# One packed load for the router's weights and norm columns, and a new order of row folds and first residual, in a two-layer diffusion step

## The edit

The host packs, for each layer, the router's weights (8x20 columns) and the norm's gain and bias as columns (8 each) into one array of 128 partitions. `mix_out` loads it with one transfer, issued in the first block ahead of the output weights, in place of four loads in the second block. The two transposes of the norm rows go. The product that sums the folded columns moves from the end of the first tile into the middle of its first half. On VectorE the row folds move from ahead of the first residual to behind the first tile's statistics, ahead of its `modulate`.

```diff
@@ mix_out, first block
+            packed = at(MLA_OUT + MH // 2 * TOK + 2 * P, KD * NR + 2 * KD)
+            wr, gain_c, bias_c = packed[:, 0:KD * NR].rearrange("p (k n) -> p k n", k=KD), packed[:, KD * NR:KD * NR + KD], packed[:, KD * NR + KD:]
...
                 def _(sp):
+                    sp.dma_start(packed, I["router"][i]).then_inc(router_in, 16)
                     for j in range(2):
...
@@ second block, loads
                     sp.wait_ge(rows_out, 16 * DEPTH)
-                    for n, v in enumerate(("ln1_g", "ln1_b")):
-                        sp.dma_start(rows[0:KD, n, :], I[v][i].rearrange("(k p) -> k p", p=P)).then_inc(rows_in, 16)
-                    sp.dma_start(wr[:, :, 0:G], I["moe_w_group"][i].rearrange("(k p) n -> p k n", p=P)).then_inc(wr_in, 16)
-                    sp.dma_start(wr[:, :, G:NR], I["moe_w_expert"][i].rearrange("(k p) n -> p k n", p=P)).then_inc(wr_in, 16)
                     for c in range(2):
...
@@ second block, TensorE
                     def half_way(t, j):
                         if t == 0 and j == 0:
-                            pe.wait_ge(rows_in, 32)
-                            for n in range(2):
-                                last = T.transpose(bank(7)[:, n * KD:(n + 1) * KD], rows[0:KD, n, :], ident[0:KD, 0:KD])
-                            last.then_inc(rows_t, 1)
+                            pe.wait_ge(sums_done, 1)
+                            T.matmul(bank(7)[:, P:P + 4 * NR], ones, folded.rearrange("p a c n -> p (a c n)"), start=True, stop=True).then_inc(summed, 1)
...
                     def after(t, j):
-                        if t == 0 and j == 1:
-                            pe.wait_ge(sums_done, 1)
-                            T.matmul(bank(7)[:, P:P + 4 * NR], ones, folded.rearrange("p a c n -> p (a c n)"), start=True, stop=True).then_inc(summed, 1)
@@ second block, VectorE
-                    dve.wait_ge(wr_in, 32)
-                    dve.wait_ge(rows_t, 1)
+                    dve.wait_ge(router_in, 16)
...
-                    dve.wait_ge(ln_in, 32)
-                    dve.wait_ge(mod_in, 64)
-                    for c in range(2):
-                        dchain.step(V.tensor_tensor(h2[:, c, :], gb[:, 1, :], sc2[:, c, :], ALU.mult))
-                    dchain.join(dve)
-                    dchain.step(V.tensor_tensor(sh2, sh2, h2, ALU.add))
-                    dchain.step(V.tensor_tensor(sc2, sc2, bc(gb[:, 0, :], 1, 2), ALU.mult))
-                    dchain.join(dve)
                     dve.wait_ge(g1_in, 32)
                     for t in range(NT):
                         residual(t, 0)
...
                         dchain.step(V.scalar_tensor_tensor(shifted[:, t, :], ...
+                        if t == 0:
+                            dve.wait_ge(ln_in, 32)
+                            dve.wait_ge(mod_in, 64)
+                            for c in range(2):
+                                dchain.step(V.tensor_tensor(h2[:, c, :], gb[:, 1, :], sc2[:, c, :], ALU.mult))
+                            dchain.join(dve)
+                            dchain.step(V.tensor_tensor(sh2, sh2, h2, ALU.add))
+                            dchain.step(V.tensor_tensor(sc2, sc2, bc(gb[:, 0, :], 1, 2), ALU.mult))
+                            dchain.join(dve)
                         if t < NT - 1:
                             modulate(t)
```

More of the change, by code:

```diff
@@ L761, in mix_out @@
             HT = kt // 2
+            NR, HP = G + NE, KD // 2
+            router_in = sem(f"{name}_routerin")
+            packed = at(MLA_OUT + MH // 2 * TOK + 2 * P, KD * NR + 2 * KD)
+            wr, gain_c, bias_c = packed[:, 0:KD * NR].rearrange("p (k n) -> p k n", k=KD), packed[:, KD * NR:KD * NR + KD], packed[:, KD * NR + KD:]
             tr, ev_a, ev_d = (sem(f"{name}_{n}") for n in ("tr", "eva", "evd"))
@@ L794, in mix_out @@
             g1, sc2, sh2, gb, h2 = (at(BIG + 2 * D * n, 2, D) for n in range(5))
-            NR, HP = G + NE, KD // 2
-            wr, wc, wt = at(BIG + 10 * D, KD, NR), at(BIG + 10 * D + KD * NR, 2, KD, NR), at(BIG + 10 * D + 3 * KD * NR, 2, KD, NR)
-            rows = at(BIG + 10 * D + KD * NR, 2, P)
+            wc, wt = at(BIG + 10 * D, 2, KD, NR), at(BIG + 10 * D + 2 * KD * NR, 2, KD, NR)
             tmp = at(BIG + 11 * D, 2, BANK)
@@ L834, in mix_out @@
             half, gated, ready, h2_done, stored_h2 = (sem(f"{name}_{n}") for n in ("half", "gated", "ready", "h2", "h2st"))
-            g1_in, ln_in, mod_in, rows_in, wr_in = (sem(f"{name}_{n}") for n in ("g1in", "lnin", "modin", "rowsin", "wrin"))
-            rows_t, wc_done, sums_done, summed, exact_done = (sem(f"{name}_{n}") for n in ("rowst", "wc", "sums", "summed", "exact"))
+            g1_in, ln_in, mod_in = (sem(f"{name}_{n}") for n in ("g1in", "lnin", "modin"))
+            sums_done, summed, exact_done = (sem(f"{name}_{n}") for n in ("sums", "summed", "exact"))
             turned, t_copied, logit, taken, based = (sem(f"{name}_{n}") for n in ("turned", "tcopied", "logit", "taken", "based"))
@@ L1032, in _ @@
                     dchain.step(V.tensor_scalar(beyond, first_slot, -1.0, float((NE - 1) * P), ALU.mult, ALU.add))
-                    dve.wait_ge(wr_in, 32)
-                    dve.wait_ge(rows_t, 1)
+                    dve.wait_ge(router_in, 16)
                     m = modc[:, i, 4 * KD:5 * KD, :]
-                    dchain.step(V.tensor_tensor(scale_c, m, bc(bank(7)[:, 0:KD], 2, 2), ALU.mult))
-                    do(V.tensor_tensor(shift_c, m, bc(bank(7)[:, KD:2 * KD], 2, 2), ALU.mult))
+                    dchain.step(V.tensor_tensor(scale_c, m, bc(gain_c, 2, 2), ALU.mult))
+                    do(V.tensor_tensor(shift_c, m, bc(bias_c, 2, 2), ALU.mult))
                     do(V.tensor_tensor(shift_c, shift_c, modc[:, i, 3 * KD:4 * KD, :], ALU.add))
@@ L2689 @@
     arrays["in_moe_w2"] = np.ascontiguousarray(w2.reshape(DEPTH, NE, 2, P, D).transpose(0, 1, 3, 2, 4))
+    wg, we = (arrays.pop(f"in_moe_w_{n}").reshape(DEPTH, KD, P, -1).transpose(0, 2, 1, 3) for n in ("group", "expert"))
+    gains = [arrays[f"in_ln1_{n}"].reshape(DEPTH, KD, P).transpose(0, 2, 1) for n in ("g", "b")]
+    arrays["in_router"] = np.concatenate([np.concatenate([wg, we], 3).reshape(DEPTH, P, -1)] + gains, 2)
     arrays["in_ada_w"] = by_partition(arrays["in_ada_w"], ADA_CW, 2)
```

## The computation

```python
def _block(x, mod, mixer, ln, moe):
    sh1, sc1, g1, sh2, sc2, g2 = jnp.split(mod[:, None, :], 6, axis=-1)
    y, extras = mixer(x * (1.0 + sc1) + sh1)          # ends in "... @ w_out"
    x = _layer_norm(DEEPNORM_ALPHA * x + g1 * y, ln[0], ln[1])
    x = _layer_norm(DEEPNORM_ALPHA * x + g2 * _hier_moe(x * (1.0 + sc2) + sh2, *moe), ln[2], ln[3])
    return x, extras

def _hier_moe(x, w_group, b_group, w_expert, b_expert, w1, w3, w2):
    ...
    g_prob = jax.nn.softmax((xt @ w_group + b_group).astype(jnp.float32), axis=-1)
    ...
    e_logits = (xt @ w_expert + b_expert).astype(jnp.float32).reshape(b * t, MOE_GROUPS, MOE_PER_GROUP)
    ...
```

## Where the time went without the edit

| | before |
|---|---|
| median of 3 runs | 1704.1 us (1701.24 to 1704.81) |
| profiled execution | 1703.38 us, span 1701.3 us |
| mean granted TensorE clock | 0.928 |
| PE busy | 1464.4 us (86%) |
| DVE busy | 880.3 us (52%) |
| L932, the output projection's matmuls, both layers | 179.8 us busy, 400 records |

### One profiled run, no edit

The page is one execution under the profiler, slowest core; times in us unless marked ns, Lnnn a source line. Parts: engine busy times, 40 slices in busy tenths (PEclk is TensorE's granted clock), DMA queues, the critical chain, the costliest instruction groups (busy, mean ns, idle before and its releaser), DMA issues. The chain is left out here.

```text
span 1701.3 us, 23472 instructions
## 1 busy us (share of the span) xinstructions
PE 1464.4 (86%) x8533; PEld 1104.6 (65%) x8534; DVE 880.3 (52%) x1483; ACT 601.5 (35%) x1059; POOL 178.6 (10%) x151
## 2 busy tenths in 40 slices
PE   4699999948599789879999299997997796999984
PEld 1588888847456535456666299996995354666651
DVE  1411121175558543454666546536996565645556
ACT  2311212143245302133554552115775022534443
POOL 1100000022100002331110200000000143101102
PEclk9899999978799899989999599997997897999997
DMA  7456654540100370267997512101002606968864
GB/s 289 187 221 229 231 206 181 175 101 1 34 1 2 111 225 15 92 252 260 389 384 289 214 57 72 72 25 53 2 1 91 196 25 229 380 251 307 326 226 185
DMA packets 81629, 280.12 MB, mean 165 GB/s; under 512 B 12488, under 2 KB 35792, under 8 KB 59504
## 3 DMA queue, kind: packets, MB, share of 16 engines
q1 hardware_dynamic: 70560, 239.17, 38.8%
q0 software_dynamic: 10096, 36.33, 5.9%
q10 hardware_dynamic: 864, 3.15, 0.5%
HBM read 249.02 MB, written 34.85 MB: 167 GB/s over the span
## 5 line engine op out<-in xcount | busy, mean ns | idle before, releaser
L548 PEld LDWEIGHTS psum<-exact 128*128 128x128 f32 x1920 | 235.4, 190 | 46.6 <-issue 46.6
L548 PE MATMUL psum<-exact 128*128 128x258 f32 x1920 | 245.2, 286 | 12.9 <-PEq L393 12.9
L2057 PE MATMUL psum<-exact,exact 128*128 128x512 f32 x912 | 230.8, 408 | 1.9 <-DVE exact L2202 1.9
L2057 PEld LDWEIGHTS psum<-exact,exact 128*128 128x128 f32 x912 | 171.2, 188 | 55.1 <-issue 17.2
L932 PE MATMUL psum<-higher 128*128 128x512 f32 x400 | 179.8, 603 | 3.1 <-PEq L763 1.7
L2353 PE MATMUL psum<-exact,exact 128*128 128x256 f32 x1440 | 176.0, 285 | 5.5 <-DVE exact L2460 5.5
L2353 PEld LDWEIGHTS psum<-exact,exact 128*128 128x128 f32 x1440 | 175.1, 194 | 5.9 <-DVE exact L2460 5.9
L2066 PE MATMUL psum<-lower,higher 128*128 128x512 f32 x304 | 139.8, 603 | 0.6
L932 PEld LDWEIGHTS psum<-higher 128*128 128x128 f32 x400 | 75.3, 193 | 89.8 <-issue 88.0
L2211 DVE TENSOR_TENSOR exact<-higher,exact 128x2048 fp32r<-128x2048 f32 x40 | 91.7, 2292 | 54.9 <-ACT exact L2157 52.8
L618 DVE COPY lower<-psum 128x258 f32<-128x258 f32 x40 | 17.1, 426 | 155.4 <-PE psum L548 155.4
(11 more groups left out here) (355 smaller groups left out, 2187.4 us busy)
## 6 DMA issues: line engine op xcount, KB each, us to landing
lower<-in_moe_w SPq DMA_DIRECT2D x56, 1024.0 KB, 8.0
higher<-in_ada_w SPq DMA_DIRECT2D x48, 1024.0 KB, 4.9
higher<-in_moe_w SPq DMA_DIRECT2D x40, 1024.0 KB, 7.0
y_rows<-higher SPq DMA_DIRECT2D x32, 512.0 KB, 5.3
higher<-in_ev_w_in SPq DMA_DIRECT2D x15, 1032.0 KB, 6.8
higher<-in_od_w_in SPq DMA_DIRECT2D x12, 1024.0 KB, 4.8
lower<-mod_rows SPq DMA_DIRECT2D x14, 512.0 KB, 7.5
higher<-in_ev_w_out SPq DMA_DIRECT2D x4, 1536.0 KB, 12.8
```

The costliest lines, as they stand in the source:

```text
L548: last = T.matmul(bank(g % W_BANKS)[:, 0:cw], a, b[:, k], start=(k == 0 and m == 0), stop=(k == KD - 1 and m == 2))
L2057: last = T.matmul(bank(2), a[:, k, :], w, start=(k == 0 and m == 0), stop=(k == KD - 1 and m == 2))
```

## On the chip

Run time went down by 1.4%.

| | before | after |
|---|---|---|
| median | 1702.67 us (4 runs, 1699.45 to 1704.81) | 1679.24 us (4 runs, 1677.17 to 1680.74) |
| ratio of the times | | 0.9858, 95% interval 0.9845 to 0.9872 |
| profiled execution | 1703.38 us, span 1701.3 us | 1677.17 us, span 1674.4 us |
| mean granted TensorE clock | 0.928 | 0.935 |
| first to last output matmul, layer 0 | 125.2 us | 114.6 us |

The change saves 23.4 us. From first to last output matmul layer 0 is 10.6 us shorter and layer 1 12.55 us, together 23.15 us, so the gain is all inside this stage. Between the two stages the time is the same, 601.15 us before and 601.10 us after. The two profiled spans differ by more, 26.9 us, because layer 0's output matmuls began 2.9 us earlier.

A forecast was written before the change was run, and what follows sets the result against it. The prediction took TensorE to bound the output projection in both layers. Savings of 9.5 and 12.7 us, less about 1 us for delayed first weights, gave 21 us, hence 1683 us, range 1676 to 1692 us.

The forecast's parts named there:

- Layer 0 was put at 9.5 us: Layer 0's output projection: norm-row stop, transposes, slow matmuls and the first tile's residual wait all go, saving 9.5 us.
- Layer 1 was put at 12.7 us: Layer 1's output projection: first-turn wait and cold work go, 11.7 us, plus perhaps 1 us at second half's turn.
- The row folds were expected to find room between tiles 0 and 1: VectorE in the output projection: some 7 us of row folds lie between tiles 0 and 1 without a new wait.
- The gain was expected to last to the end: Stages after the output projection: they start on what it finishes, so its gain should last to the end.
- The packed load was charged 1 us: Start of the output projection: the packed load may hold the first weights back by under 1 us a layer.
- The way to a slower kernel: Output matmuls: a third of 400 at 0.67 us from a lower clock, about 30 us, 1713 us; chance of slower 0.03.

## Review

### Why the prediction was right

The forecast was 1683 us in a range of 1676 to 1692, from a gain of 21 us; measured were 1679.24 us and 23.4 us. Of the 3.8 us between the two times 1.4 us are not the change's: the kernel before stood at 1704.1 us then and at 1702.67 us with one more run. The main cause of the gain: in the output projection of both layers TensorE no longer stands still, first for the norm rows that queued behind the output weights, then at the first turn (the transposes of the finished tile) for a residual that VectorE made only after the row folds, which themselves waited for the modulation rows. Its idle time between the first and the last output matmul fell from 7.83 to 0 us in layer 0 and from 10.49 to 0.80 us in layer 1, and its busy time fell by 2.8 and 2.9 us, mostly because no matmul runs at the half clock any more. Together that is 23.15 us.

- **Layer 0 was put at 9.5 us, from a 6.07 us stop for the norm rows, 0.38 us of transposes, 1.65 us of slow matmuls and a 1.39 us wait at the first turn.** Measured 10.6 us. What was left out is the other wait of the same turn, 0.37 us; the slow matmuls came to more, since the output matmuls of layer 0 were busy for 107.34 us before and 105.29 us after, 2.05 us.
- **Layer 1 was put at 12.7 us, chiefly an 8.28 us wait at the turn and the cold work around it.** Measured 12.55 us. That the two are so close is in part luck: the old waits and the slow or dropped work come to 13.35 us (10.49 and 2.86 us), and a new wait of 0.80 us, put at nothing in the forecast, takes some of it back.
- **The row folds were expected to find room between tiles 0 and 1, with no new wait.** In layer 0 that held: the second tile's residual ended 3.8 us before TensorE turned that tile. In layer 1 it missed: the second tile's turn waits 0.80 us for the residual. One step of that residual took 2.40 us, while GpSimd was at work from 1332.41 to 1334.76 us, where the same step took 0.69 us in the first tile; that excess is more than the wait, but no run separates the two.
- **The gain was expected to last to the end.** It did: from the last output matmul of layer 0 to the first of layer 1 it is 601.15 us before and 601.10 us after.
- **The packed load was charged 1 us for delaying the first weights.** That term was mis-sized: the wait ahead of the first output matmul was 1.46 us before and 1.64 us after in layer 0, and 1.68 us in both in layer 1, where the block's boundary ends it and not the weights. The charge and the short layer 0 term are most of what separates 21 from 23.4 us.
- **The way to a slower kernel was a lower clock from the unbroken stream.** The trace shows the opposite: the granted clock of the stages rose from 0.97 and 0.95 to 1.00 and 1.00. In the kernel before, the 3.66 us behind layer 0's stop of 6.07 us ran at 0.50, that is at 1.2 GHz, and the 12.80 us behind them at 1.00, 2.4 GHz. With the row folds ahead of the first residual again, TensorE was granted 0.50 behind a wait of 7.35 us, and the next ten output matmuls took 5.81 us where ten undisturbed ones take 4.46. A short wait did not do this: behind the 1.28 us stop in layer 1 of the kernel before, 22 matmuls took 9.71 us, 0.44 each, and the granted clock stayed at 1.00. The Trainium skill, "TensorE: Matmul & The Clock Gate", section "HAM oscillation — how this bites in real kernels", says that a matmul stream interrupted by long waits for data falls back to the half clock and starts cold again. The trace agrees: the clock fell with the waits of 6.07 and 7.35 us, and not with the one of 1.28 us.

The prediction added the two layers' terms one wait after the other, and that hid that they don't belong to separate parts of the change. With the packed load, the dropped transposes and the product's new place but the row folds still ahead of the first residual, the kernel took 1703.28 us, no gain at all (ratio to the kernel before 1.0008, 0.9996 to 1.002): TensorE arrived earlier at the first turn and waited 7.35 us there in layer 0 and 10.00 us in layer 1, because the modulation rows, for which the folds wait, landed only 26.05 and 20.1 us after the first output matmul, 1.5 and 0 us earlier than before. With the new order alone it took 1689.43 us, a gain of 12.6 us (2.0 us in layer 0, 9.65 us in layer 1), with the stops for the norm rows, 6.11 and 2.36 us, still there. Both together give 23.4 us. So the two terms hold as a sum for the whole change, and not as what each part is worth.

The packed load's place in the queue matters because of the product that sums the folded columns. With the load issued behind the output weights the kernel took 1697.22 us, 18.0 us more than the changed one: TensorE stopped for 4.92 and 3.71 us at that product, ran slowly afterwards, and started layer 0 2.2 us late. With the load still there and the product back at the end of the first tile it took 1682.26 us, within 3.0 us of the changed kernel, with overlapping intervals. The Trainium skill, "DMA: Bandwidth & Descriptors", section "Queues, rings and completion order", says that each DMA engine takes the descriptors of a ring in order. The trace agrees in that the 88 KB load issued behind four weight loads landed 9.8 us after the first output matmul in layer 0, while ahead of them it had landed before that matmul (the folds that need it ran at 586.02 us, the matmul at 586.27 us).

### What to carry to other kernels

When the busiest engine stops twice for two different producers, what is saved at the first stop can be lost again at the second: compute when the second producer would be ready if the first stop were gone, before pricing either. Here the packed load alone was worth 0 us, the new order alone 12.6 us, and both 23.4 us. A stop also has a tail, the matmuls at half clock behind it: of the 23.15 us some 5 us were such slow work (5.6 us less the two dropped transposes), against 17.5 us of idle time. And a small load that something needs early goes ahead of the large ones in its queue, with its consumer no earlier than it lands.

### What the runs showed of the hardware that was not expected

- In layer 0 the packed load of 88 KB, issued behind four of 1.5 MB, took 3.22 and 3.42 us just to issue, where ahead of them it took 0.34 us, and so it held up the end of its block: TensorE's wait there grew from 1.64 us to 3.80 and 3.75 us. In layer 1, behind four of 1 MB, it took 2.13 and 2.09 us against 0.35, and the stage did not start late (1.68 us each time).
- Behind that wait of 3.75 us the next 4 us were granted 0.58 of the clock, and 48 matmuls took 22.53 us, where 48 undisturbed ones take 20.80 us.
- In the kernel after, VectorE waits for the first tile's root from ScalarE, which takes it behind its copies of the turned tile, 6.45 us in layer 0 and 3.32 us in layer 1; the row folds stand behind that wait and start at 617.45 us in layer 0. In layer 1 the wait is longer than the 0.80 us that the second tile's turn lost. No run tried the folds ahead of it.
